# Embedding norm folded into the key and feature weights of a hybrid decoder layer

### Which function is being tuned?

```python
h = layer_norm(x, ln_emb_g, ln_emb_b)            # 2048 x 1024
proj = h @ w_in[i]
u_s5, x_rg, g_rg, q, k, v, qi, ki, wi = jnp.split(proj, pts, axis=-1)
y_s5 = s5_mixer(u_s5, ...)                       # diagonal state space, 256 channels
y_rg = rglru_mixer(x_rg, g_rg, ...)              # conv of 4 taps, then a gated recurrence
y_at = dsa_mixer(q, k, v, qi, ki, wi, positions) # indexer, top 256 keys, attention
mix = jnp.concatenate([y_s5, y_rg, y_at], axis=-1) @ w_out[i]
h = layer_norm(ALPHA * h + mix, ln1_g[i], ln1_b[i])
gate_up = h @ ffn_w_up[i]
ffn = (jax.nn.silu(g_ff) * u_ff) @ ffn_w_down[i]
ple = jax.nn.sigmoid(h @ ple_w_gate[i]) * (p[i] @ ple_w_proj[i])
h = layer_norm(ALPHA * h + ffn + ple, ln2_g[i], ln2_b[i])
```

### What was edited?

The norm of x is no longer applied to the rows that make the keys and features. The host passes x also in channel-major form (`x_turned`), so TensorE turns only the core's own rows. The gain, and the mean taken off each column, are folded into the key and feature weights; the reciprocal deviation of each row is applied behind the product, and the bias of the norm as constant vectors. The key product is made of high and low fp32r halves, made by ScalarE and GpSimd for x. The keys are scaled and roped in their PSUM bank. `h_spill` is gone: the feature stage loads `x_turned` again. The features are scaled by a spread row of reciprocal deviations on GpSimd. The S5 phases are made ahead of the keys, the other setup lies at other key tiles than before.

```diff
@@ constants
+FOLD_AT = 6
+FEATURE_CONSTANTS_AT = 10
-POWERS_AT = {3: slice(0, 2), 5: slice(2, 3), 7: slice(3, 4)}
-PHASES_AT = {9: (1, 2, 4, 8, 16), 11: (32, 64), 13: (128,)}
+POWERS_AT = {3: slice(0, 2), 8: slice(2, 3), 12: slice(3, 4)}
@@ sync
+            for g in range(XT_SLOTS, TILES):
+                sp.wait_ge(kv_ready, g - XT_SLOTS + 1)
+                xT_load(g)
+                if g + 3 < GT:
+                    x_load(g + 3)
...
-            sp.wait_ge(h_spilled, 16 * NB)
-            sp.wait_ge(kv_ready, TILES)
             for b in range(NB):
-                if b >= 2:
-                    sp.wait_ge(feat_ready, 4 * (b - 1))
-                sp.dma_start(hT[b % 2], h_spill[b]).then_inc(h_loaded[b % 2], 16)
...
+                for g in (2 * b, 2 * b + 1):
+                    if b < 2:
+                        sp.wait_ge(kv_ready, TILES - XT_SLOTS + 1 + g)
+                    else:
+                        sp.wait_ge(feat_ready, 2 * (b - 1))
+                    xT_load(TILES + g)
@@ load_cut
+                elif m < EARLY + LATE // 2:
+
+                    sp.wait_ge(bu_ready, NST)
@@ gpsimd
+            def xT_lower(g):
+                slot = g % XT_SLOTS
+                pool.wait_ge(xT_split, g + 1)
+                pool.tensor_tensor(xT_low[:, slot, :, :], xT[:, slot, :, :], xT_high[g % HIGH_SLOTS].bitcast(f32),
+                                   ALU.subtract).then_inc(xT_ready, 1)
...
+            def scale_features(b):
+
+                xr = xr_t[b % 2]
+                spread = spread_t[b // 2 % 2][:, BLK * (b % 2):BLK * (b % 2 + 1)]
+                pool.wait_ge(spread_taken, b // 2 + 1)
+                pool.wait_ge(feat_taken, 2 * b + 1)
+                pool.tensor_tensor(xr[:, :, 3:BLK + 3], xr[:, :, 3:BLK + 3],
+                                   spread.unsqueeze(1).to_broadcast([P, 2, BLK]), ALU.mult).then_inc(xr_scaled, 1)
...
+                pool.wait_ge(feat_taken, 2 * b + 2)
+                u = u_ph[:, :, :, STEP * b:STEP * (b + 1)]
+                pool.tensor_tensor(u, u, spread.rearrange("p (i f) -> p f i", f=PH).unsqueeze(1).to_broadcast(
+                    [P, 2, PH, STEP]), ALU.mult).then_inc(u_scaled, 1)
+
             for b in range(NB):
+                scale_features(b)
                 conv(b)
+                if b in (0, 2):
+                    spread_rstd(b // 2 + 2)
                 if b:
                     recur(b - 1)
             pool.wait_ge(gate_taken, 2)
             gelu_arg(gate_t, gelu_t, gate_arg)
             recur(NB - 1)
+            pool.wait_ge(u_biased, 3)
+            pool.tensor_tensor(u_ph[:, :, :, 0], u_ph[:, :, :, 0],
+                               valid8[:, :].unsqueeze(1).to_broadcast([P, 2, PH]), ALU.mult).then_inc(u_masked, 1)
@@ scalar
+            def xT_higher(g):
+                act.wait_ge(xT_loaded[g % XT_SLOTS], 16 * (g // XT_SLOTS + 1))
+                if g >= HIGH_SLOTS:
+                    act.wait_ge(kv_ready, g - HIGH_SLOTS + 1)
+                act.activation(xT_high[g % HIGH_SLOTS], xT[:, g % XT_SLOTS, :, :], ACT.Copy).then_inc(xT_split, 1)
...
+            act.wait_ge(u_scaled, NB)
+            for c in (0, 1):
+                act.activation(u_ph[:, c, :, :], u_ph[:, c, :, :], ACT.Identity, bias=feat_bias[:, 2 + c:3 + c]
+                               ).then_inc(u_biased, 1)
@@ vector
+            def fold(w, n, label, done):
+
+                dve.wait_ge(turned, TURN[label] + 1)
+                mean = tbank[TURN[label] % 2][:, 0:n]
+                for k in range(KT):
+                    ins = dve.scalar_tensor_tensor(w[:, k, :], w[:, k, :], ln_gb[:, 0, k:k + 1], mean,
+                                                   ALU.mult, ALU.subtract)
+                ins.then_inc(done, 1)
...
+            def rope_keys(g):
+
+                out, rows = bank[g % 2][:, 0:K_N], bank[g % 2][:, KV_N:KV_N + K_N]
+                dve.scalar_tensor_tensor(rows, out, rstd[:, R + g:R + g + 1], k_bias[:, :], ALU.mult, ALU.add
+                                         ).then_inc(k_taken, 1)
+                dve.wait_ge(k_taken, g + 1)
...
+                dve.tensor_tensor(halves[2], halves[0], cs, ALU.mult)
+                dve.tensor_tensor(halves[1], halves[0][:, :, ::-1, :], sn, ALU.mult).then_inc(rope_step, 1)
...
-            norm_tiles((4, 5))
-
             dve.wait_ge(act_setup, 5)
+            s5_constants()
+            fold(w_kv_t, KV_N, ("kv_spread",), kv_folded)
...
+            stat_tiles((3,))
+            dve.wait_ge(kv_high, 3)
+            for i, (first, n) in enumerate(((0, 4), (4, 3), (7, 1))):
+                ins = dve.tensor_tensor(w_kv_low[:, first:first + n, :], w_kv_t[:, first:first + n, :],
+                                        w_kv_high[i].bitcast(f32), ALU.subtract)
+            ins.then_inc(kv_folded, 1)
+
+            s5_phases((1, 2, 4, 8, 16))
             for r in range(R):
                 dve.wait_ge(qi_ready, 2 * r + 2)
...
+            s5_phases((32, 64, 128))
             for r in range(R):
                 dve.wait_ge(q_ready, r + 1)
@@ tensor
             for b in range(NB):
-                if b + 1 < NB:
-                    x_turn(("h", b + 1), R * (b + 2))
-                for k in (2, 3):
-                    pe.wait_ge(*consumed(("h", b, k)))
                 for g in (2 * b, 2 * b + 1):
+                    pe.wait_ge(xT_ready, g + 1)
                     if g >= 2:
                         pe.wait_ge(rope_summed, 2 * R + g - 1)
                         pe.wait_ge(v_taken, g - 1)
                     for k in range(KT):
-                        at = (g % 2) * P
-                        ins = whole(bank[g % 2][:, 0:320], hT[b % 2][:, k, at:at + P], w_kv_t[:, k, :], k == 0, k == KT - 1)
+                        i, at = HIGH_OF[k]
+                        _, ins = product(bank[g % 2][:, 0:KV_N], [xT_high[g % HIGH_SLOTS][:, k, :], xT_low[:, g % XT_SLOTS, k, :]],
+                                         [w_kv_high[i][:, at, :], w_kv_low[:, k, :]], k == 0, k == KT - 1)
                     ins.then_inc(kv_ready, 1)
```

More of the change, by code:

```diff
@@ L87, in turn_order @@
 def turn_order():
-    order = [("own", k) for k in range(4)] + [("h", 0, k) for k in range(4)]
+    order = [("own", k) for k in range(4)] + [("kv_sums",), ("kv_spread",), ("v_bias",)]
     order += [("iq", r, a) for r in range(R) for a in (0, 1)]
-    for b in range(NB):
-        if b + 1 < NB:
[L93 to L96, removed]
+    for g in range(TILES):
+        if g:
+            order.append(("key", g - 1))
+        if g == FOLD_AT:
+            order += [("feat_sums",), ("feat_spread",), ("feat_bias",)]
     order.append(("key", TILES - 1))
@@ L193, in trunk_kernel @@
         hits_long = sb("hits_long", [P, WIDTH[1]], f16)
+        with nc.sbuf_tensor("k_bias", [P, K_N], f32) as k_bias:
+            pass
         hits = [sb("hits_short", [P, WIDTH[0]], f16), hits_long]
@@ L416, in _ @@
                 x_load(n)
-            sp.dma_start(w_kv_t, w_kv).then_inc(kv_loaded, 16)
+            for g in (0, 1):
+                xT_load(g)
+            x_load(4)
+            for g in (2, 3):
+                xT_load(g)
             sp.dma_start(blk[:, :], blocks).then_inc(blocks_loaded, 16)
@@ L450, in _ @@
                                  ).then_inc(u_moved, 16)
-            for m in range(2 * RING):
+            for m in range(RING + 2):
                 load_cut(m)
@@ L683, in _ @@
             act.activation(sin_t[:, :, 0, :], by_tile(tmp_a), ACT.Sin, scale=-1.0).then_inc(act_setup, 1)
-            h_block(0)
+            take(("v_bias",), v_bias[:, :], tbank[TURN["v_bias",] % 2][:, 1:2])
+            act.wait_ge(kv_folded, 1)
+            act.wait_ge(act_setup, 5)
+            for i, (first, n) in enumerate(((0, 4), (4, 3), (7, 1))):
+                act.activation(w_kv_high[i], w_kv_t[:, first:first + n, :], ACT.Copy).then_inc(kv_high, 1)
+            def xT_higher(g):
[3 more added lines that the diff above has]
+                act.activation(xT_high[g % HIGH_SLOTS], xT[:, g % XT_SLOTS, :, :], ACT.Copy).then_inc(xT_split, 1)
+            for g in (0, 1):
+                xT_higher(g)
             for r in range(R):
@@ L692, in key_high @@
                 high(("key", g), key_cols[:, :, g * P:(g + 1) * P], heads_of(("key", g), 3))
[L694 to L702, removed]
+            for g in range(TILES):
+                if g + 2 < TILES:
+                    xT_higher(g + 2)
+                act.wait_ge(rope_summed, 2 * R + g + 1)
+                act.activation(vals[:, g, :], bank[g % 2][:, K_N:KV_N], ACT.Copy, scale=rstd[:, R + g:R + g + 1]
+                               ).then_inc(v_taken, 1)
+                if g:
+                    key_high(g - 1)
+                if g == FOLD_AT:
+                    take(("feat_sums",), sums_t[0:R, :], tbank[TURN["feat_sums",] % 2][0:R, :], scale=sums_scale[0:R, :])
+                    take(("feat_bias",), feat_bias[:, :],
```

(66 more changed lines are left out.)

338 lines of the change are left out of this document (213 added, 125 removed).

### Where does the old version spend its time?

One profiled execution on the slowest core, in us unless ns is written; L12 is line 12 of the kernel. 1 busy time (PEld: TensorE's weight loads), 2 busy tenths in 40 slices (PEclk: granted clock), 3 DMA queues, 4 the chain that ended last, 5 costly groups with the idle time before them and its releaser, 6 DMA issues.

```text
span 801.5 us, 8999 instructions; the slowest of 8 cores (787.4 to 801.5 us)
## 1 busy us (share of the span) xinstructions
PE 687.8 (86%) x3204; PEld 537.9 (67%) x3204; DVE 489.6 (61%) x933; ACT 358.0 (45%) x630; POOL 359.8 (45%) x273
## 2 busy tenths in 40 slices
PE   3958999899989999998157799779798999999992
PEld 2636666566578888886046576568676888888882
DVE  2688788868979689999589787531531221111116
ACT  2034222316932666787543244733643344443430
POOL 2000010000912455666802433243348988888881
PEclk9987787777878889999589899989999999999997
DMA  9833454153001111304002000054854556556601
GB/s 273 288 105 105 137 148 136 54 157 105 1 1 53 52 54 53 105 1 106 0 1 79 1 1 1 1 145 165 246 193 157 186 192 191 192 185 187 188 20 52
DMA packets 22780, 86.49 MB, mean 108 GB/s; under 512 B 2640, under 2 KB 5072, under 8 KB 20048
## 3 DMA queue, kind: packets, MB, share of 16 engines
q1 hardware_dynamic: 22736, 85.93, 34.2%
HBM read 74.38 MB, written 9.44 MB: 105 GB/s over the span
## 4 chain that ended last, share of the span: by engine, by line
PE 54%; DVE 18%; ACT 10%; POOL 9%; issue 5%; DMA 3%; SPq 1%; ACTq 0%; DVEq 0%; POOLq 0%
PE bank L1474 19%; PE bank L1465 9%; PE bank L1467 9%; PE bank L1466 9%; PE bank L1454 4%; DMA area_b<-in_x_seq 2%; PE bank L1604 2%; DVE stats L911 2%; DMA scores<-in_p_own 1%; POOL area_d L546 1%; ACT area_d L757 1%; POOL rstd L484 1%; POOL area_d L557 1%; POOL area_l_parts L615 1%; POOL area_d L548 1%
## 5 line engine op out<-in xcount | busy, mean ns | idle before, releaser
L1474 PE MATMUL bank<-area_a,area_b 128*128 128x256 f32 x512 | 124.7, 410 | 0.0
L1474 PEld LDWEIGHTS bank<-area_a,area_b 128*128 128x128 f32 x512 | 106.3, 208 | 17.1
L615 POOL TENSOR_TENSOR area_l_parts<-area_b,area_l_parts 128x1024 fp32r<-128x1024 f32 x36 | 87.6, 2458 | 29.5 <-ACT area_l_parts L807 29.5
L1474 PE MATMUL bank<-area_d,area_a 128*128 128x320 f32 x256 | 90.6, 520 | 0.0
L615 POOL TENSOR_TENSOR area_l_parts<-area_c,area_l_parts 128x1024 fp32r<-128x1024 f32 x34 | 83.8, 2491 | 14.8 <-ACT area_l_parts L807 14.8
L1465 PE MATMUL bank<-area_l_parts,keys_parts 128*128 128x512 f32 x208 | 82.2, 395 | 4.7 <-DVE area_l_parts L1306 2.6
L1454 PE MATMUL bank<-ident,area_b 128*128 128x128 f32 x336 | 58.1, 311 | 29.1 <-DVE area_b L926 11.2
L1467 PE MATMUL bank<-area_l_parts,keys_parts 128*128 128x512 f32 x208 | 81.1, 390 | 0.0
L1466 PE MATMUL bank<-area_l_parts,keys_parts 128*128 128x512 f32 x208 | 81.0, 389 | 0.0
L1474 PEld LDWEIGHTS bank<-area_d,area_a 128*128 128x128 f32 x256 | 58.3, 233 | 25.6 <-issue 4.7
L1454 PEld LDWEIGHTS bank<-ident,area_b 128*128 128x128 f32 x336 | 43.5, 156 | 45.3 <-issue 17.2
(11 more groups left out here) (296 smaller groups left out, 1425.1 us busy)
## 6 DMA issues: line engine op xcount, KB each, us to landing
area_b<-in_ffn_w_up SPq DMA_DIRECT2D x22, 512.0 KB, 4.5
area_c<-in_ffn_w_up SPq DMA_DIRECT2D x22, 512.0 KB, 4.6
area_b<-in_x_seq SPq DMA_DIRECT2D x16, 512.0 KB, 7.8
h_spill<-area_a SPq DMA_DIRECT2D x8, 1024.0 KB, 6.2
area_a<-h_spill SPq DMA_DIRECT2D x8, 1024.0 KB, 6.0
area_b<-in_ffn_w_down SPq DMA_DIRECT2D x12, 512.0 KB, 4.0
area_c<-in_ffn_w_down SPq DMA_DIRECT2D x10, 512.0 KB, 4.0
ring<-in_w_out SPq DMA_DIRECT2D x8, 512.0 KB, 5.4
```

What stands on the lines that cost most here:

```text
L615: pool.tensor_tensor(low, ring_of(m)[0], high.bitcast(f32), ALU.subtract).then_inc(split_low, 1)
L1474: return pe.matmul(dst, left, right, start=start, stop=stop)
```

### How fast was the old version?

| | before |
|---|---|
| time, median of 3 runs | 820.69 us (803.5 to 824.23) |
| time of the profiled execution | 803.43 us |
| its span, slowest core | 801.5 us |
| PE, DVE, ACT, POOL busy | 687.8, 489.6, 358.0, 359.8 us |
| mean granted clock, die 0, die 1 | 0.906, 0.908 |
| HBM read, written | 74.38 MB, 9.44 MB |
| PE and DVE busy, 0 to 20 us | 7.22, 4.45 us |
| PE and DVE busy, 20 to 40 us | 20.00, 12.97 us |
| PE and DVE busy, 40 to 60 us | 11.88, 17.13 us |
| PE and DVE busy, 100 to 140 us | 36.62, 32.53 us |
| PE and DVE busy, 240 to 320 us | 80.00, 68.05 us |

### What happened to the run time?

New time over old: 1.071, so slower.

The changed kernel takes 1.071 times as long as the kernel before (95% interval 1.048 to 1.094). The two runs behind that ratio took 855.2 and 857.8 us; the profiled one is that of 857.8 us, beside 803.4 us for the profiled execution before, so 54 us are to be explained. 804 us was forecast, with 826 us as the upper end.

A forecast was written before the change was run, and what follows sets the result against it. Key stage bound by TensorE, then VectorE; late features by the ScalarE and GpSimd chain. 803.4 - 7 (key stage) + 6 (features) + 3 (bias over u), 1 off for transfers, is about 804 us; range 780 to 826 us.

The forecast's parts named there:

- The key stage was to end 7 us earlier: Key stage, to the first indexer matmuls at 188.20 us: VectorE becomes the limit, so it ends only some 7 us earlier.
- 17 in the forecast: VectorE in the key stage: weight folds, low half of the key weight, one more pass per key rope, about 17 us.
- the right engine: Key stage: bound by TensorE with VectorE close behind, busy 32.23 of 40 us; VectorE becomes the limit after the change.
- 13 us of saved row norms: VectorE in the key stage: loses sixteen row normalisations of 813 ns, 13 us.
- TensorE was to gain over 30 us by itself: Key stage: without the turns of x and with three fp32r passes, TensorE alone could gain over 30 us.
- The feature stage was to repay 6 us: Late feature blocks, bound by ScalarE and GpSimd: two added GpSimd products cost 1 us a block, six blocks, 6 us.
- the 9 us forecast for recurrence and bias together: Feature stage to attention: 6 us for GpSimd's products in the recurrence, 3 us for the bias over u and mask.
- The bias over u was to cost 3 us: Before attention: bias over u, then its mask, stands ahead of GpSimd's select at 399.75 us, 3 us more.
- The FFN was to stay untouched: FFN, behind attention: untouched by the change, no term in the sum.
- The transfers were to give back 1 us: Whole kernel: less transfer traffic takes 1 us off.
- The way named as the strongest on the other side: Key stage: VectorE's setup fits idle time, ends 25 us earlier, about 785 us; chance of faster by over 2%: 0.28.

### Why was the prediction wrong?

**The key stage was to end 7 us earlier; it ended 24.6 us later, and that is the main cause: the largest single part of the 54 us between the profiled executions.** VectorE had 23 us of new work there, for 17 in the forecast, and longer waits. Behind this part come the feature stage with 13.7 us, attention with 4.5 and the FFN with 12.8 (medians of the eight cores). The forecast had the right engine: VectorE takes over from TensorE as the limit among the keys. With two of three passes of the key product left out the stage was only 3.2 us shorter; with VectorE's new passes left out as well (the folds, the low half of the key weights, the scale and bias ahead of the rope) the first indexer matmul came 15.5 us earlier, and VectorE had 15.5 us less to do. Putting the S5 phases back among the keys let the first key start 23 us earlier and ended the stage 2.4 us earlier: the end is set by the sum of what VectorE has to do and to wait for. The step that failed is the balance of that sum. The prediction set 17 us of new work against 13 us of saved row norms and let idle time absorb the rest and more. The 13 us were saved. The new work measured 23 us: 9.2 for the two folds, 7.4 for the low half, 6.8 for the scale and bias. VectorE was busy 11.3 us longer by the end of the stage (143.6 for 132.3), not 4, x reached it 4.7 us later, and its idle time grew by 6.2 us instead of shrinking. Three terms were missed or too small. Of the low half's 7.4 us, 4.4 us were lost to GpSimd working beside it. VectorE waits 6.1 us for TensorE to sum the columns of the feature weights. And ScalarE's copy of the values, which has to wait for the rope's sum, stands ahead of its copy of the keys, for which VectorE then waits 12.2 us in 15 pieces where it had waited 0.5; with the order of the two turned round and all work kept, only 3.4 us came back, as VectorE then waited for TensorE instead.

**TensorE was to gain over 30 us by itself.** The key product's passes come 0.147 us apart at full clock (99.23, 99.37, 99.52 us in the trace), 3.5 us a tile for 24 of them, against 5.27 us a tile before at a clock of 0.76 to 0.81; as the clock was, tiles of the changed kernel took 3.8 to 6.2 us. Up to the first indexer matmul TensorE was busy 26 us less (116.8 for 143.2), so the estimate of over 30 us was near. Little of it reached the kernel: with the product back in fp32, and the halves gone with it, the stretch among the keys was 4.1 us longer and its end still 4.6 us earlier.

**The feature stage was to repay 6 us, through GpSimd's two products a block.** The mechanism was right: a block takes 16.9 to 17.1 us for 16.0. On cores at full clock, the stage from the first indexer matmul to GpSimd's select that opens attention grew from 198.9 us (core 2 before) to 212.1 us (core 2 after). That is 13 us, against the 9 us forecast for recurrence and bias together.

**The bias over u was to cost 3 us.** It is 5.1 us of waiting, and there is a second part that was not seen: the transfers of u start behind it, and attention needs the buffer that they empty. With the bias moved ahead of the last block, a core with a like course of the clock gained 6.6 us between the first indexer matmul and the output projection, and the way from the select to the output projection was back at its old 139 us on every core.

**The FFN was to stay untouched.** Its instructions did, but not its time: on four of eight cores TensorE ran it at a granted clock of 0.81 and it took 21 us longer (222 us for 201.6). The other four had that stretch in the feature stage, where it cost some 9 to 18 us (the stage took 223.7 to 230.6 us there, 212.1 to 215.1 on the four at full clock). The prediction priced no change of clock. In the kernel before, the slow stretch lay over the key stage of every core, and on cores 0 and 1 over the first half of the features too. For core 2 the sum is 23.3 (key stage) + 13.2 (features) + 3.6 (attention) + 20.7 (FFN) = 60.8 us of 60.7; for core 0 it is 25.5 + 19.0 + 5.2 + 1.7 (between output projection and FFN) = 51.4 us, where the features hold the slow stretch. Why it moved was not found: with the key product back in fp32 the keys ran at 0.76 to 0.81 again and a second slow stretch still followed.

**The transfers were to give back 1 us.** Nothing bears that out: 83.8 MB were moved before and after.

The way named as the strongest on the other side (VectorE's setup fits into its idle time, 785 us) ran in the wrong direction. The way that happened, more work and more hand-overs on the engine just below the limit, was in the text as a mechanism, and in the sum with 4 us for 11.

### What carries over to other kernels?

When TensorE is relieved and another engine stands at 80% beside it, add up that engine's whole list from its first datum to the end of the stage, new passes, waits and contention included: here that sum was the new time, and moving 23 us of it from one side of the first key to the other changed the end by 2.4 us. Moving a wait is no gain either, when the engine then waits for the next one: 11.6 us of waits for ScalarE went and 3.4 us came back. For each copy that is put behind a new wait, ask who waits for what stands next in the same queue. A pass over a whole buffer at the end of a stage costs its own length and that of every transfer, and of every reuse of the buffer, that hangs on it.

### What did the runs show of the hardware?

- VectorE and GpSimd can hold each other up. Subtractions with both inputs in SBUF took 3.30 us for 960 columns and 2.62 us for 320 while GpSimd ran a subtraction of its own from SBUF; one of 1280 columns had taken 1.49 us just before. The Trainium skill, SBUF — State Buffer, Who interferes with whom, says that such a VectorE instruction contends with a GpSimd instruction that reads SBUF, and that the ports they share are an exclusive lock. The trace agrees: the pair on VectorE ends at 64.00 us, the pair on GpSimd at 63.65, and GpSimd's second subtraction took 3.25 us for its usual 2.35. With those subtractions left out, two instructions of 8 and 16 columns took the blow instead, 2.3 us each for 0.17, and each ended within 0.03 us of the GpSimd subtraction beside it. The ropes of the keys, with one input in PSUM, kept their 0.35 to 0.56 us beside the same GpSimd instructions.
- The granted clock of TensorE can stand between its two levels (0.50 and 1.00, 1.2 and 2.4 GHz): windows of 20 us show 0.81 for 100 us and more, and fewer matmuls fit in (465 for 544 in 120 us of the FFN). The Trainium skill, TensorE: Matmul & The Clock Gate, HAM clock gate, describes such a state, 13/16 of full clock for a whole die under dense matmuls, and says that it holds while the load lasts. Here the value agrees and the course does not: in the kernel before all cores ran the FFN at 1.00 with TensorE busy 120 of 120 us, and cores 0 and 2 of one die had their slow stretches in different stages.
- A TensorE that was busy 8.5 of 40 us showed 0.50 to 0.52 between 60 and 100 us, which is the lower of its two levels.
- fp32r passes of 128 x 320 come 0.147 us apart at full clock and 0.27 us at 0.50, and the fp32 product of the same size took 5.27 us for 16 instructions, 0.33 us each, at 0.76 to 0.81.
